# Expert passes 1 to 5 with gate ahead of up and reloads by halves; shared products and the general table moved to later passes

### Which function is being tuned?

```python
def moe(x, router, router_bias, w_gate, w_up, w_down, ws_gate, ws_up, ws_down):
    scores = jax.nn.sigmoid(x.astype(jnp.float32) @ router.astype(jnp.float32))
    sel = scores + router_bias.astype(jnp.float32)
    ...
    _, eidx = lax.top_k(jnp.where(emask, sel, -jnp.inf), TOP_K)
    wsel = jnp.take_along_axis(scores, eidx, axis=-1)
    wsel = wsel / jnp.sum(wsel, axis=-1, keepdims=True) * ROUTED_SCALE
    combine = jnp.sum(jax.nn.one_hot(eidx, N_EXPERTS, dtype=jnp.float32) * wsel[..., None], axis=-2)
    h = jax.nn.silu(jnp.einsum('btd,edf->btef', x, w_gate)) * jnp.einsum('btd,edf->btef', x, w_up)
    routed = jnp.einsum('btef,efd->btd', h * combine[..., None].astype(x.dtype), w_down)
    shared = (jax.nn.silu(x @ ws_gate) * (x @ ws_up)) @ ws_down
    return routed + shared
```

### Which lines change?

Passes 1 to 5 of both layers multiply by the gate weights first and signal `plan_pe`, then by the up weights and signal `gu_done`; the sync engine issues the gate halves of the reload at the first signal and the up halves at the second, as pass 0 did before. The shared expert's up product moves from pass 4 to pass 8 and its down products from passes 11 and 19 to 14 and 20; the load of the shared down weight follows it, from pass 5's reload to pass 9's. The general path's table moves from pass 1 to pass 5. `plan_pe` has 11 steps a layer instead of 6, and so all its waits change their numbers (left out below where nothing else changes).

```diff
@@ -60,7 +60,8 @@
 FIRST = [sum(SUBS[q][-1] + 1 for q in BODY[:i]) for i in range(len(BODY))]
 PER_ROUND = sum(SUBS[q][-1] + 1 for q in BODY)
 
-SHARED_UP, SHARED_DOWN = 4, (11, 19)
+SHARED_UP, SHARED_DOWN = 8, (14, 20)
+HALVED, EXTRAS = 5, 5
 END_PLACES = (1, 2, 3)
 
 
@@ -176,7 +177,10 @@
 """.split()
 
 PLAN_DVE = {"keys_ready": 1, "cols_ready": 2, "nb_ready": 3, "m_cols_ready": 4}
-PLAN_PE = {"keys_spread": 1, "ids_done": 2, "gate_done": 3, "hi_done": 4, "table_done": 5, "extra_done": 6}
+PLAN_PE = {"keys_spread": 1, "ids_done": 2, "gate_done": 3, "hi_done": 4, "table_done": 5}
+PLAN_PE.update({f"gate_done_{p}": 5 + p for p in range(1, HALVED + 1)})
+PLAN_PE["extra_done"] = 6 + HALVED
+PLAN_STEPS = len(PLAN_PE)
 SEMAPHORES += PAIR_SEMAPHORES + [f"x{L}_{n}" for L in (0, 1) for n in ["loaded"] + PAIR_SEMAPHORES]
 
 
@@ -575,7 +579,11 @@
                 done = L * PASSES + p + 1
                 gates = expert_ids(GATES_FREED[p])
                 if p == 0:
-                    eng.wait_ge(s.plan_pe, PLAN_PE["gate_done"] + 6 * L)
+                    eng.wait_ge(s.plan_pe, PLAN_PE["gate_done"] + PLAN_STEPS * L)
+                    for n, e in gates:
+                        load_half(gate_place(n % GATE_SLOTS), 0, a["moe_w_gate"][L, e], gate_loaded(n))
+                elif p <= HALVED:
+                    eng.wait_ge(s.plan_pe, PLAN_PE[f"gate_done_{p}"] + PLAN_STEPS * L)
                     for n, e in gates:
                         load_half(gate_place(n % GATE_SLOTS), 0, a["moe_w_gate"][L, e], gate_loaded(n))
                 eng.wait_ge(s.gu_done, done)
@@ -587,6 +595,9 @@
                         load_down(down_place(2), a["moe_w_down"][L, 2], s.down2_loaded)
                     else:
                         load_gate_up(gate_place(4), a["moe_w_gate"][L, 4], a["moe_w_up"][L, 4], s.slot4_loaded)
+                elif p <= HALVED:
+                    for n, e in gates:
+                        load_half(gate_place(n % GATE_SLOTS), 1, a["moe_w_up"][L, e], gate_loaded(n))
                 else:
                     ends = [(n, e) for n, e in gates if n in END_EXPERTS]
                     for n, e in gates:
@@ -1191,12 +1202,21 @@
             def moe(L):
                 def pass_gate_up(p):
 
+                    j = L * PASSES + p
+
                     def wait_loaded():
                         for q, times in gate_turn(p):
                             first_ = slot_value(N_EXPERT[L] + q) if q < RING else 32 * ((GATE_LOADS - 1) * L + 1)
                             eng.wait_ge(sem[f"slot{q}_loaded"], times * 32 + first_)
 
-                    gate_up(s, L * PASSES + p, lanes(p, GATE_SLOTS), wait_loaded)
+                    if p > HALVED:
+                        gate_up(s, j, lanes(p, GATE_SLOTS), wait_loaded)
+                        return
+                    eng.wait_ge(s.xg_act, j + 1)
+                    eng.wait_ge(s.xg_dve, j + 1)
+                    wait_loaded()
+                    half_gate_up(j, 0, lanes(p, GATE_SLOTS), s.plan_pe)
+                    half_gate_up(j, 1, lanes(p, GATE_SLOTS), s.gu_done)
 
                 def pass_down(p):
 
@@ -1368,7 +1388,7 @@
                             turn_gains(2)
                     elif more:
                         scatter(s, j - 1, 1, 1 - i, opens)
-                    if opens:
+                    if p == EXTRAS:
                         plan_extras()
                     if p == SHARED_UP:
                         shared_up()
@@ -2468,7 +2488,7 @@
 
                 def extra_table():
 
-                    eng.wait_ge(s.plan_pe, PLAN_PE["extra_done"] + 6 * L)
+                    eng.wait_ge(s.plan_pe, PLAN_PE["extra_done"] + PLAN_STEPS * L)
                     dve.keep(eng.tensor_copy(xtab[0:1, X_IDS:X_IDS + XITEMS], PS[0:1, 5, 256:288]))
                     table = PS[:, 5, 288:416].rearrange("p (s w x) -> p w s x", s=NS, w=2)
                     for sub in range(2):
@@ -2487,7 +2507,7 @@
                             if not (last and i == 1):
                                 one_hots(s, item + 4, j + 1, (i + 1) % 2)
                             hidden(s, j)
-                            if first:
+                            if isinstance(it, int) and it * 2 + i == EXTRAS:
                                 extra_table()
                         if isinstance(it, int) and it * 2 + i == SHARED_UP:
                             shared_hidden()
```

More of the change, by code:

```diff
@@ L2409, in moe @@
                 copy_gathered(s, L * PASSES)
-                eng.wait_ge(s.plan_pe, PLAN_PE["keys_spread"] + 6 * L)
+                eng.wait_ge(s.plan_pe, PLAN_PE["keys_spread"] + PLAN_STEPS * L)
                 dve.keep(eng.tensor_scalar(above[0:E, :], PS[0:E, 3, 64:128], nb[0:E, 0, 8:9], None, ALU.is_gt))
@@ L2430, in moe @@
                 copy_slots(s, L * PASSES, wT[0])
-                eng.wait_ge(s.plan_pe, PLAN_PE["ids_done"] + 6 * L)
+                eng.wait_ge(s.plan_pe, PLAN_PE["ids_done"] + PLAN_STEPS * L)
                 eng.tensor_copy(xtab[0:1, 0:COLS], PS[0:1, 3, 128:128 + COLS]).then_inc(s.xtable_ready, 1)
@@ L2434, in moe @@
                 hidden(s, L * PASSES)
-                eng.wait_ge(s.plan_pe, PLAN_PE["hi_done"] + 6 * L)
+                eng.wait_ge(s.plan_pe, PLAN_PE["hi_done"] + PLAN_STEPS * L)
                 eng.wait_ge(s.plan_dve, PLAN_DVE["nb_ready"] + 4 * L)
@@ L2460, in spread_table @@
                     table = PS[:, 2, 0:4 * COLS].rearrange("p (s w e) -> p w s e", s=NS, w=2)
-                    eng.wait_ge(s.plan_pe, PLAN_PE["table_done"] + 6 * L)
+                    eng.wait_ge(s.plan_pe, PLAN_PE["table_done"] + PLAN_STEPS * L)
                     dve.keep(eng.tensor_tensor(posL[:, 2 * STATIC:COLS, :].rearrange("p e s -> p s e"),
```

### What does the profiler show before the change?

The page is one execution under the profiler, slowest core; times in us unless marked ns, Lnnn a source line. Parts: engine busy times, 40 slices in busy tenths (PEclk is TensorE's granted clock), DMA queues, the critical chain, the costliest instruction groups (busy, mean ns, idle before and its releaser), DMA issues.

```text
span 1379.4 us, 24072 instructions
## 1 busy us (share of the span) xinstructions
PE 1292.3 (94%) x9563; PEld 664.9 (48%) x9613; DVE 465.6 (34%) x1185; ACT 342.4 (25%) x695; POOL 18.4 (1%) x23
## 2 busy tenths in 40 slices
PE   7989999999999988989989999999999998998995
PEld 5757547444444433444434554644544444443442
DVE  2557534323232222222231363542223222222223
ACT  2167032212221211212131243422122122111122
POOL 2100000000000000000000000000000000000000
PEclk9999999999999999999999999999999999999999
DMA  9896899899999999999998465999999999999993
GB/s 348 216 368 246 329 368 368 337 399 408 420 420 421 421 421 420 420 420 421 416 388 298 165 218 183 364 373 399 403 420 421 420 420 421 420 420 420 420 420 146
DMA packets 114508, 507.89 MB, mean 368 GB/s; under 512 B 19036, under 2 KB 27424, under 8 KB 64352
## 3 DMA queue, kind: packets, MB, share of 16 engines
q1 hardware_dynamic: 113136, 503.42, 91.3%
q0 software_dynamic: 1008, 2.45, 0.6%
q10 hardware_dynamic: 256, 0.49, 0.1%
HBM read 504.18 MB, written 2.14 MB: 367 GB/s over the span
## 4 chain that ended last, share of the span: by engine, by line
PE 69%; DMA 22%; DVE 4%; ACT 2%; SPq 2%; issue 2%; ACTq 0%; DVEq 0%
PE PS L854 67%; DMA ring<-in_moe_w_up 13%; DMA W<-in_moe_w_up 6%; DMA W<-in_mod_w 2%; SPq L554 1%; DVE W L2165 1%; DMA ring<-in_mod_w 1%; PE PS L1145 1%; DVE hT L2010 0%; PE PS L862 0%; PE PS L1471 0%; ACT W L1744 0%; ACT W L1743 0%; DVE W L2162 0%; DVE diag L2032 0%
## 5 line engine op out<-in xcount | busy, mean ns | idle before, releaser
L854 PE MATMUL PS<-ring,W 128*32 128x512 f32 (+5 forms) x3112 | 582.9, 576 | 25.0 <-DMA W<-in_moe_w_up 13.2
L854 PE MATMUL PS<-W 128*128 128x128 bf16 (+7 forms) x3114 | 482.5, 367 | 12.8 <-DMA ring<-in_moe_w_up 6.9
L854 PEld LDWEIGHTS PS<-ring,W 128*32 128x32 f32 (+2 forms) x3112 | 180.0, 121 | 242.7 <-issue 228.1
L854 PEld LDWEIGHTS PS<-W 128*128 128x128 bf16 (+4 forms) x3114 | 224.1, 111 | 137.0 <-issue 126.8
L854 PE MATMUL PS<-W,junk 128*128 128x128 bf16 x848 | 116.7, 219 | 0.0
L2296 DVE TENSOR_TENSOR diag<-PS,diag 128x512 f32<-128x512 f32 x100 | 69.2, 692 | 139.3 <-ACT diag L1798 139.3
L854 PE MATMUL PS<-ring,hT 128*128 128x512 f32 x256 | 114.4, 596 | 0.8 <-issue 0.5
L2273 DVE SCALAR_TENSOR_TENSOR W<-W,PS 128x256 f32<-128x256 f32 x52 | 25.0, 480 | 261.7 <-ACT W L1785 261.7
L2290 DVE COPY W<-PS 128x512 f32<-128x512 f32 x53 | 36.7, 692 | 221.3 <-PE PS L854 221.3
L854 PE MATMUL PS<-diag,W 128*128 128x512 bf16 (+2 forms) x374 | 101.3, 394 | 8.9 <-issue 7.8
L1798 ACT CAST diag<-PS 128x512 bf16<-128x512 f32 x100 | 58.5, 585 | 190.9 <-PE PS L854 190.9
(11 more groups left out here) (278 smaller groups left out, 836.8 us busy)
## 6 DMA issues: line engine op xcount, KB each, us to landing
ring<-in_moe_w_down SPq DMA_DIRECT2D x104, 1024.0 KB, 24.3
ring<-in_moe_w_gate SPq DMA_DIRECT2D x88, 1024.0 KB, 21.0
ring<-in_moe_w_up SPq DMA_DIRECT2D x88, 1024.0 KB, 24.0
W<-in_moe_w_gate SPq DMA_DIRECT2D x41, 1024.0 KB, 20.5
W<-in_moe_w_up SPq DMA_DIRECT2D x41, 1024.0 KB, 24.1
W<-in_moe_w_down SPq DMA_DIRECT2D x25, 1024.0 KB, 23.6
ring<-in_mod_w SPq DMA_DIRECT2D x28, 768.0 KB, 9.1
ring<-in_mod_w SPq DMA_DIRECT2D x16, 1024.0 KB, 10.7
```

Of the source, the lines that this page charges most:

```text
L854: return eng.matmul(out, lhsT, rhs, start=first, stop=last, skip_group_check=True)
```

### How long did it take before?

| | before |
|---|---|
| median of 3 runs | 1382.48 us (1380.34 to 1383.5) |
| profiled execution | 1381.2 us, span 1379.4 us |
| PE busy | 1292.3 us (94%) |
| PE weight load busy | 664.9 us (48%) |
| DVE busy | 465.6 us (34%) |
| ACT busy | 342.4 us (25%) |
| DMA moved | 507.89 MB, mean 368 GB/s |

### What was expected?

The weight stream was taken to bound the later passes and TensorE the first ones, where the gaps lie. Gains of 4.9 + 5.2 = 10 us, less 1, gave 1382.5 - 9 = 1373.5 us, range 1368.5 to 1380.5.

### What happened to the run time?

Change in run time: -0.22%.

| | before | after |
|---|---|---|
| median | 1383.5 us (15 runs) | 1380.45 us (15 runs) |
| ratio, 95% interval | | 0.9978 (0.9969 to 0.9988) |
| second set of runs | 1383.56 us (22 runs) | 1380.91 us (11 runs), ratio 0.9974 (0.9964 to 0.9983) |
| span of the first trace | 1379.4 us | 1375.9 us |
| span of a second trace | 1380.4 us | 1380.8 us |

The kernel became 3.0 us faster (0.22%), where 9 were forecast; in the second set the ratio gives 3.6 us (0.26%) and the two medians 2.7. The ratios are worked out from the single executions and are not the quotients of the medians.

The account below looks back on a forecast made before the run.

Parts of the forecast that it names:

- the stream bounds the later passes: From 326 to 660 us the DMA moves 421 GB/s without a gap; TensorE idles 20 us, so added work is nearly free.
- the strongest way to the slower side: Shared up in pass 8, table in pass 5: a 7 us gap per layer, dearer halved passes, 1386 us; slower 0.08.
- what the gaps were worth to the stream: First passes: 8.0 us lost in layer 0, 7.2 in layer 1; gain put at 4.9 + 5.2 = 10 us.
- The windows of the forecast: The 80 us ahead of the gapless stretch in each layer, claimed to lose 8.0 us in layer 0 and 7.2 in layer 1.
- the remainder: Gap staying before the downs of passes 1 and 2, nothing queued until they are freed: 3 us in layer 0, 2 in layer 1.
- the halves: Gate places come free half a gate/up block earlier; in pass 0 gate loads go out 3.3 us ahead of up.
- The 1 us that the forecast took off for dearer halved matmuls: Four-lane passes: halved matmuls cost TensorE more; with small new gaps, 1 us off the 10 us gain.
- that the stream's gain arrives whole at the end: Whole kernel: the 10 us of gaps closed in the first passes counted fully as time, before 1 us was taken off.

### Why the forecast of 9 us came out as 3

**The main cause.** The change makes the kernel faster because two pieces of TensorE's work, the general path's table (1.7 us) and the shared expert's up product (6.9 us), leave passes 1 and 4, in which TensorE sets the pace and the weight stream stands dry, for passes 5 and 8, in which enough loads are queued. With these moves alone (the shared down products moved too, and no pass halved) the kernel took 1378.05 us against 1383.17 (ratio 0.9974), the same within the intervals as with all parts (0.9978 and 0.9974). In the 88 us from the end of pass 0 the DMA moves 406 GB/s instead of 387 in layer 0 and 408 instead of 390 in layer 1, which with a second trace of each makes 7.5 us of stream in the two layers. With all parts in place but the shared up product put back into pass 4 the gain is gone (ratio 1.0006), and so it is with only the table put back into pass 1 (1.0010). Here the stream explains only a part: it still lost 3.5 and 4.9 us less than in the kernel before, and in the one trace of each the program's last stretch is also 2.3 and 2.8 us longer (43.6 and 44.1 us instead of 41.3), with a fall of TensorE's clock in it. Why it falls there is open. The move of the shared down products was not tested by itself.

**Right: the stream bounds the later passes, and gaps ahead of them are what can be had.** In every trace the DMA moves 420 to 421 GB/s in the mean of the 296 us that follow the early gaps, whatever work TensorE has there. The shared down products in passes 14 and 20 and the 7 us of shared up product in pass 8 opened no gap.

**Right: the strongest way to the slower side did not come.** It had the shared up product in pass 8 starve the stream for 7 us. From 340 to 420 us the changed kernel moves 419 to 420 GB/s in each 20 us, and 417 to 421 in the same 80 us of layer 1.

**Wrong in size: what the gaps were worth to the stream.** The forecast put 8.0 and 7.2 us of loss before and 3 and 2 us after, a gain of 10 us (8.0 less 3 is 5.0 and not the 4.9 of its sum). Measured from the end of pass 0 the loss was 7.0 and 6.4 us before and, in the mean of two traces, 3.0 and 2.8 after. The windows of the forecast, from 246 and 906 us, also counted 0.7 and 0.8 us in which the stream is dry at the end of pass 0, which the change does not touch; in these windows themselves the loss fell from 8.0 and 7.2 us to 4.8 and 3.4, so that the remainder was put too low by 3 us. Either way 7 to 7.5 us were left of 10.

**Wrong in its reason: the halves.** The forecast named first, among the parts that close gaps, that passes 1 to 5 multiply gate ahead of up and so reload the gate half earlier. With this alone, and the table and the shared products where they were, the stream lost 6.8 and 6.6 us, as without it, and the kernel was not faster but slower, 1385.37 us against 1383.17 (1.0016, 1.0007 to 1.0025). The rule behind it is a sum: up to the last moment at which the stream is dry, what it has lost is the elapsed time less the time of the bytes released till then. Before, that moment is the gap ahead of pass 4's down weights. Halving releases gate weights earlier and no down weights, so it closed 1.3 us of gaps in passes 1 to 3 and reopened 1.0 us in front of pass 4's. Only with the moves made does the last dry moment shift forward, and then the halves are worth about 1 us of stream in each layer (4.1 and 3.7 us lost without them, 3.0 and 2.8 with them), which no difference of times shows. The 1 us that the forecast took off for dearer halved matmuls has no run behind it: a halved pass lasts 16.5 us and a whole one 16.4. Why the halves alone cost 2.2 us stays open, as the expert stages of the one trace are within 0.3 us of those of the kernel before; that a part of this cost is also in the changed kernel is not excluded.

**Wrong: that the stream's gain arrives whole at the end.** This step cost most, some 4 of the 7.5 us. Summed over the first 428 us of each layer's expert stage, the gaps of the kernel before come to 13.9 and 11.7 us in its first trace and 14.5 and 11.8 in its second, those of the changed kernel to 10.8 and 8.2, and 10.8 and 8.5: 6.8 us of gain. The wait to look at is that of pass 23, the third from the last, for its up weights. Of the gain 2.6 and 2.5 us reach the moment at which these are there. From that wait on the path runs through TensorE in the changed kernel. In layer 0 TensorE arrives at it earlier than before, waits 4.9 and 4.5 us instead of 2.6, and finds its clock at 1.2 GHz: the 18 us around the wait have a granted clock of 0.91 and 0.81 instead of 1.00, and the gate and up block of this pass takes 9.0 and 9.7 us instead of 7.3. Of the 2.6 us 0.5 are left. Behind it the kernel before has one more wait for weights, in pass 25, up to 447.5 us after the stage's start; the changed kernel has none there, since its loads are in time and TensorE is last. So the gain at the end of pass 25's block is 1.5 us. In layer 1 the clock falls in both kernels, for longer in one of the two traces of the changed one (the block takes 10.0 us against 8.8), and 1.9 us arrive. 1.5 and 1.9 make 3.4 us, against 3.0 and 3.6 measured.

The kernel with the moves alone fits this. Its stream won 5.5 us, TensorE waits only 3.4 us at that place in layer 0, and 2.1 and 2.4 us arrive in its trace. The up weights of pass 23 are there as early as with all parts (427.3 and 427.7 us after the stage's start against 427.6 and 427.8 in the mean), so the 2 us of stream that the halves add no longer show at this wait.

That the longer wait brings the fall of the clock in layer 0 is read from eight traces: no fall behind 2.6 us, in three of them, and a fall behind 3.4 to 4.9 us, in five. In layer 1 it fell behind 2.6 us too. No run kept TensorE busy through that wait, so the cause of the fall is argued from these and not shown by an experiment. Nor is it shown where the difference between 3.4 us of stream in each layer and 2.6 us at pass 23's weights goes.

The Trainium skill, "TensorE: Matmul & The Clock Gate", Part 1 (The HAM clock gate), names these two levels, 1.2 GHz when the array has been idle and 2.4 GHz when it has been busy, and says that the number of slow matmuls at a kernel's start varies between runs of one kernel. The traces show the two levels, and such a variation in the middle of a kernel: between the layers the same wait of 2.5 us left the clock at full speed in one trace of the kernel before and halved it for 3.4 us in the other, for 1.6 us of time (164.6 and 166.2 us for that stage).

### What carries over to other kernels?

Where a stream starves early and then bounds the rest, find the last moment at which it is dry, and ask of each edit whether it shortens the time up to that moment or adds bytes released by then. Work moved out of that time counts in full for the stream; a load that is only issued earlier inside it, and would have been released before its end anyway, counts for nothing. Then ask who is last at the end: once the stream was early here, the path went over to TensorE, which stood in longer waits and ran behind them at the lower clock. Executions of one kernel spread over 6 us, and one fall of the clock moved a stage by 1.6 us, against a gain of 3 us. So compare stages, take a second trace of both kernels before explaining one, and look at which of the executions a trace is of.

### What did the runs show of the hardware?

TensorE's granted clock fell to half 9 to 12 times in each of the eight traces, in stretches of about 3.4 us or twice that. From 190 us on it fell behind each of the seven waits of 4 to 5 us, behind most but not all of those of 2.2 to 3.6 us, and twice in the closing stretch behind none over 1.1 us. A fall of 3.4 us cost 1.6 us between the layers, where TensorE set the pace. Matmuls of 256 columns in place of 512 over the same four lanes, with twice the weight loads, took 7.11 us for a gate and up block instead of 7.07.
